# Four weight-block sums per gate/up pair as accumulating DMAs in a two-layer decoder step

### What does this kernel compute?

```python
def swiglu(x, w_gu, w_down):            # D_MODEL = 1024, D_FF = 2816
    gu = x @ w_gu
    return (jax.nn.silu(gu[..., :D_FF]) * gu[..., D_FF:]) @ w_down
...
    x = x + 0.5 * swiglu(rms_norm(x, p['ffn1_norm'][l]), p['ffn1_w_gu'][l], p['ffn1_w_down'][l])
    ...   # mixer: RG-LRU in layer 0, sliding-window attention in layer 1
    x = x + 0.5 * swiglu(rms_norm(x, p['ffn2_norm'][l]), p['ffn2_w_gu'][l], p['ffn2_w_down'][l])
```

### Which lines change?

Pair 0 keeps its sums on VectorE (`first_x14`, `first_sums`). For every other pair, SyncE loads the first up block a second time, into the place of X1. GpSimd then issues three DMAs that add one raw block, or two, to another in SBUF: X1 and X4 in one (512 KB), then X2, then X3 (256 KB each). Each waits for the one before; X2 also waits for the residue of A11 and A12, which it overwrites. `block_sums` is called at five places of GpSimd's program, between its other work.

```diff
@@ load_pair, on SyncE
+                if g:
+                    sp.dma_start(pair_raw(g, R_X1), up_row[:, 0:BW].unsqueeze(1)).then_inc(pair_landed[g % 2], 16)
@@ on ScalarE
             def hi_a(g):
-                act.wait_ge(pair_landed[g % 2], 32 * (g // 2 + 1))
+                act.wait_ge(pair_landed[g % 2], pair_in(g))
...
             def hi_x12(g):
-                act.wait_ge(x2_made, g + 1)
+                act.wait_ge(*((x2_made[g % 2], added(g)) if g else (first_x2_made, 1)))
...
             def hi_x43(g):
-                act.wait_ge(x3_made, g + 1)
+                act.wait_ge(*((x3_made[g % 2], added(g)) if g else (first_x3_made, 1)))
@@ on VectorE: sum_x14 and sum_x23 and their calls go; for pair 0 alone:
+            def first_sums():
+                dve.wait_ge(first_x14_made, 1)
+                dve.wait_ge(a_lo_made, 1)
...
+            def first_x14():
+                dve.wait_ge(pair_landed[0], pair_in(0))
...
@@ window, on VectorE
                 lo_a22(g)
                 if g + 1 < g1:
-                    sum_x14(g + 1)
                     lo_a(g + 1)
...
                 if g + 1 < g1:
-                    sum_x23(g + 1)
                     lo_x12(g + 1)
@@ on GpSimd
+            def add_x14(g):
+                pool.wait_ge(pair_landed[g % 2], pair_in(g))
+                pool.dma_start(pair_raw(g, R_X1, 2), pair_raw(g, R_A22, 2), accum_op=ALU.add).then_inc(x14_made[g % 2], 16)
+            def add_x2(g):
+                pool.wait_ge(x14_made[g % 2], added(g))
+                pool.wait_ge(a_lo_made, g + 1)
+                pool.dma_start(pair_raw(g, R_A11), pair_raw(g, R_X1), accum_op=ALU.add).then_inc(x2_made[g % 2], 16)
+            def add_x3(g):
+                pool.wait_ge(x2_made[g % 2], added(g))
+                pool.dma_start(pair_raw(g, R_A12), pair_raw(g, R_A11), accum_op=ALU.add).then_inc(x3_made[g % 2], 16)
+            def block_sums(g0, g1):
+                for g in range(g0, g1):
+                    add_x14(g)
+                    add_x2(g)
+                    add_x3(g)
+            block_sums(1, FT)
...
+            block_sums(FT, 2 * FT + 2)
...
+            block_sums(2 * FT + 2, 2 * FT + 3)
...
+            block_sums(2 * FT + 3, 3 * FT)
...
+            block_sums(3 * FT, 4 * FT)
```

More of the change, by code:

```diff
@@ L280, in build @@
         x43_lo_made = sem("x43_lo_made")
-        x14_made = sem("x14_made")
-        x2_made = sem("x2_made")
-        x3_made = sem("x3_made")
+        x14_made = [sem(f"x14_made{i}") for i in range(2)]
+        first_x14_made = sem("first_x14_made")
+        first_x2_made = sem("first_x2_made")
+        first_x3_made = sem("first_x3_made")
+        x2_made = [sem(f"x2_made{i}") for i in range(2)]
+        x3_made = [sem(f"x3_made{i}") for i in range(2)]
         p1_done = sem("p1_done")
@@ L465, in sample_place, with pair_in, added @@
             return sample_cols(a)[64 * h2:64 * h2 + 64, 4 * g:4 * g + 4]
+        def pair_in(g):
+            return 48 * (g // 2 + 1) - 16 * (g % 2 == 0)
+        def added(g):
+            return 16 * ((g + 1) // 2)
         def pairs_of(f, c):
@@ L1455, in lo_x43 @@
                 sub(gv(g_lo, X4, 2), pair_raw(g, R_A21, 2, 3), gv(g_hi, X4, 2).bitcast(F32), x43_lo_made)
[L1457 to L1471, removed]
+            def first_sums():
+                dve.wait_ge(first_x14_made, 1)
+                dve.wait_ge(a_lo_made, 1)
+                nc.vector.tensor_tensor(pair_raw(0, R_A11), pair_raw(0, R_X1), pair_raw(0, R_A11),
+                                        ALU.add).then_inc(first_x2_made, 1)
+                dve.wait_ge(first_x2_made, 1)
+                nc.vector.tensor_tensor(pair_raw(0, R_A12), pair_raw(0, R_A11), pair_raw(0, R_A12),
+                                        ALU.add).then_inc(first_x3_made, 1)
+            def first_x14():
+                dve.wait_ge(pair_landed[0], pair_in(0))
+                nc.vector.tensor_tensor(pair_raw(0, R_X1, 2), pair_raw(0, R_A21).broadcast_to([P, 2, BW]),
+                                        pair_raw(0, R_A22, 2), ALU.add).then_inc(first_x14_made, 1)
             def gate_sum(g):
@@ L1550, in first_windows @@
                 lo_a22(g + 1)
-                sum_x14(g + 2)
-                sum_x23(g + 2)
                 hid_lo(g, 0)
@@ L1590, in ffn @@
                         elif m == 5:
-                            sum_x14(g1)
                             lo_a(g1)
-                            sum_x23(g1)
                         elif m == 6:
@@ L1693, in mixer_out @@
                         prep_next(j)
-                    if m == 6:
-                        sum_x23(g)
                     if m == KD - 1:
@@ L1712, in mixer_out @@
                         add_square(m, stat)
-                    if m == 4:
-                        sum_x14(g)
                 prep_next(j0 + KD - 1)
@@ L1993, in _ @@
                 if i == 0:
-                    sum_x14(0)
+                    first_x14()
                     lo_a(0)
-                    sum_x23(0)
+                    first_sums()
                 if i == 1:
```

### What did one profiled run look like?

One profiled execution on the slowest core, in us unless ns is written; L12 is line 12 of the kernel. 1 busy time (PEld: TensorE's weight loads), 2 busy tenths in 40 slices (PEclk: granted clock), 3 DMA queues, 4 the chain that ended last, 5 costly groups with the idle time before them and its releaser, 6 DMA issues.

```text
span 1985.0 us, 35099 instructions
## 1 busy us (share of the span) xinstructions
PE 1953.0 (98%) x14489; PEld 1928.4 (97%) x14489; DVE 1495.6 (75%) x2150; ACT 962.9 (49%) x1507; POOL 58.6 (3%) x80
## 2 busy tenths in 40 slices
PE   6999999999999999999999999999999999999998
PEld 6999999999999999999999999999988999999998
DVE  7869669678889688588797884895476796875974
ACT  7536335337756345245554452453265663552542
POOL 0000000002200000000000000000010000000000
PEclk9999999999999999999999999999999999999999
DMA  3322222322222223223212322233200122232221
GB/s 140 110 80 107 86 86 86 107 75 80 81 88 85 83 88 110 92 87 107 75 69 86 107 86 86 89 115 107 84 22 1 65 102 90 87 107 69 102 96 59
DMA packets 55152, 172.70 MB, mean 87 GB/s; under 512 B 6320, under 2 KB 12752, under 8 KB 54976
## 3 DMA queue, kind: packets, MB, share of 16 engines
q1 hardware_dynamic: 52624, 165.50, 24.2%
q0 software_dynamic: 784, 3.04, 0.4%
q10 hardware_dynamic: 1584, 1.90, 0.3%
HBM read 167.72 MB, written 3.69 MB: 86 GB/s over the span
## 4 chain that ended last, share of the span: by engine, by line
PE 89%; DVE 6%; ACT 2%; issue 2%; ACTq 0%; POOL 0%; POOLq 0%; DVEq 0%
PE ps L591 45%; PE ps L564 39%; DVE gw L1430 1%; PE ps L825 1%; PE ps L850 1%; PE ps L932 1%; PE ps L835 1%; DVE raw L1460 1%; DVE rstd L1681 1%; DVE gw_f L1764 0%; PE ps L690 0%; DVE w_lo L1430 0%; DVE raw L1467 0%; ACT xs_hi L1150 0%; ACT w_hi L986 0%
## 5 line engine op out<-in xcount | busy, mean ns | idle before, releaser
L591 PE MATMUL ps<-xs_hi,gw 128*128 128x288 f32 x4928 | 995.5, 296 | 19.0 <-DVE gw L1430 15.8
L591 PEld LDWEIGHTS ps<-xs_hi,gw 128*128 128x128 f32 x4928 | 794.9, 188 | 22.4 <-DVE gw L1430 17.1
L591 PE MATMUL ps<-xs_lo,gw 128*128 128x288 f32 x2464 | 727.8, 295 | 0.0
L591 PEld LDWEIGHTS ps<-xs_lo,gw 128*128 128x128 f32 x2464 | 463.4, 188 | 0.3
L1430 DVE TENSOR_TENSOR gw<-raw,gw 128x1024 fp32r<-128x1024 f32 (+1 forms) x352 | 382.3, 1089 | 51.5 <-ACT gw L1008 31.6
L564 PE MATMUL ps<-act_hi,w_hi 128*128 128x288 f32 x1648 | 352.8, 296 | 0.9 <-DVE w_lo L1430 0.7
L564 PE MATMUL ps<-act_lo,w_hi 128*128 128x288 f32 x1648 | 352.7, 296 | 0.0
L564 PE MATMUL ps<-act_hi,w_lo 128*128 128x288 f32 x1648 | 352.6, 296 | 0.0
L986 ACT ACTIVATE w_hi<-raw 128x1024 fp32r<-128x1024 f32 (+1 forms) x140 | 141.2, 1009 | 379.5 <-PE ps L564 375.8
L564 PEld LDWEIGHTS ps<-act_hi,w_hi 128*128 128x128 f32 x1648 | 265.4, 189 | 1.3 <-issue 1.3
L564 PEld LDWEIGHTS ps<-act_lo,w_hi 128*128 128x128 f32 x1648 | 265.5, 189 | 0.0
(11 more groups left out here) (210 smaller groups left out, 1987.0 us busy)
## 6 DMA issues: line engine op xcount, KB each, us to landing
raw<-w_gu SPq DMA_DIRECT2D x176, 512.0 KB, 4.1
raw<-w_dn SPq DMA_DIRECT2D x32, 512.0 KB, 3.6
raw<-w_dn SPq DMA_DIRECT2D x32, 384.0 KB, 3.2
raw<-w_dn SPq DMA_DIRECT2D x32, 320.0 KB, 3.0
raw<-w_rec SPq DMA_DIRECT2D x20, 512.0 KB, 3.3
raw<-w_dn SPq DMA_DIRECT2D x32, 192.0 KB, 3.1
raw<-w_out SPq DMA_DIRECT2D x8, 512.0 KB, 3.3
raw<-w_q SPq DMA_DIRECT2D x8, 512.0 KB, 3.3
```

The lines of the kernel that those rows point to most:

```text
L591: ins = nc.tensor.matmul(ps[:, bank, 0:HT], gv(wt, w)[:, 0, p * P:(p + 1) * P], xb(xt, p, b)[:, 0, :], start=start and i == n == 0, stop=s ...
```

### What were the times without the change?

| what | value |
|---|---|
| median of 3 runs | 1984.52 us (1984.48 to 1984.69) |
| span of the profiled execution | 1985.0 us |
| PE busy | 1953.0 us (98%) |
| DVE busy | 1495.6 us (75%) |
| ACT busy | 962.9 us (49%) |
| POOL busy | 58.6 us (3%) |
| sum_x14 (L1460) on DVE, 88 times | 107.2 us |
| one sum_x14, and the two adds of sum_x23 (L1467, L1470) | 1.22, 0.68 and 0.69 us |
| moved by the DMA engines | 172.70 MB, 87 GB/s |

### What did the forecast say?

TensorE, busy for 1953.0 of 1985.0 us, was taken to bound the kernel. A ring of 13.4 us, 2.2 us over the pair's time, in some 64 turns adds 140 us: 2125 us, range 1995 to 2270.

### Faster or slower?

New time over old: 1.1777, so slower.

The kernel takes 2338.47 us (median of 3 runs, 2333.14 to 2341.49) against 1984.52 us before: a ratio of 1.1777 (95% interval 1.1761 to 1.1793), 354 us slower. The forecast was slower too, but with 2125 us and a range up to 2270 us: 140 us of loss where 354 us came.

A forecast was written before the change was run, and what follows sets the result against it.

The forecast's parts named there:

- VectorE's work is off the path: On VectorE, the 2.6 us of sums removed per pair free at most a few of TensorE's idle microseconds.
- X2 and X3 close a ring: From pair to pair, the second and third sums' transfers and the work between take 13.4 us, 2.2 us over the pair's time.
- The work that stays in the ring: ScalarE and VectorE work from the third sum's landing to the next pair's second sum being issued: 6.0 us.
- The length of the two transfers: Second and third sums by DMA: 3.5 to 4.5 us estimated for each, 3.7 us used; 5.2 us are left for both.
- an accumulating transfer is longer than a plain one: In the DMA sums, adding also reads the destination, one reason for 3.5 to 4.5 us against 3.0 us for a load.
- 64 of 76 turns show it: Inside chunks, some 64 of 76 pairs show the ring's 2.2 us, after slack in each chunk: 140 us.
- The way to the other side: Both DMA sums take under 2.6 us each, TensorE never waits, time stays at 1984 us; chance within 0.2%: 0.11.

### Why was the prediction right in kind and too small?

The main cause: the second and third weight-block sums (X2 and X3) became two DMA transfers, one behind the other, in a ring of waits that runs from each gate/up pair to the next, and X2 runs beside the load of a later pair's weights, which makes it 5.8 us long in place of 3.3. One turn of that ring went from 11.19 us to a median of 16.11 us. Over the 76 turns inside the chunks the ring made 309.7 us of the 346.1 us by which the profiled executions differ.

**That VectorE's work is off the path: right.** VectorE lost 209 us of work, TensorE had been busy for 1953.0 of 1985.0 us, and no time was won. With the first transfer alone (X1 and X4) on DMA, VectorE lost 90 us of work (1495.6 to 1405.3) and the kernel took 1987.11 us against 1984.64 us.

**That X2 and X3 close a ring: right.** The prediction said that X2 may only be issued when the residue of A11 and A12 is made, which waits, by ScalarE's fixed order, for X3 of the pair before. With X2 and X3 alone on DMA the kernel took 2266.96 us, although each of the two took only 3.3 us there (the sum of X1 and X4, 1.22 us, stood in the ring again); with X1 and X4 alone it took 1987.11 us. With all transfers kept and only the order on ScalarE and VectorE changed, so that the residue no longer waits for X3, it took 2204.88 us in place of 2338.47.

**The work that stays in the ring, put at 6.0 us: right.** From X3's landing to the issue of the next X2 it measured 6.3 us in the mean, of which some 0.5 us are the step from the residue to the issue; in the turn that the profile after shows it was 6.9 us.

**The length of the two transfers, put at 3.7 us each: this term failed.** In that turn they measured 9.0 us together, 5.7 us for X2 and 3.3 us for X3, where the prediction had 7.4 us; over all turns the medians were 5.8 and 3.3 us. X3 came out just under the prediction's own bounds of 3.5 to 4.5 us, X2 more than 1 us above them. The prediction named the load in flight, but gave it only a part of 0.7 us for each transfer. It takes some 2.5 us of X2: the load of 1.25 MB is issued at 351.61 and X2 at 353.26, so they share the DMA engines. With the load held until X2 had landed, X2 took 3.3 us, and X3, which then met the load, 7.4 us at the median (2444.97 us in all). The stretch goes with the load. With copies in place of additions X2 was 4.9 us long, again 2.5 us or so more than X3. A smaller term, the step from X2's landing to X3's issue (0.3 us), stood nowhere in the sum.

Behind this observation stands a statement of the Trainium skill. Its page "DMA: Bandwidth & Descriptors", section "SWDGE vs HWDGE vs iDMA", says that transfers issued by GpSimd and by SyncE feed different queues inside each DMA engine and that the engine takes them in turn. The trace agrees as far as it goes: in a turn with the load held back, neither went first. X3 took 8.6 us in place of 3.3, and the load's last 256 KB landed 8.2 us after their issue, where the median is 4.5 us with X1 and X4 alone on DMA.

**That an accumulating transfer is longer than a plain one: right.** X3 took 3.3 us as an addition and 2.3 us as a copy (medians), and with copies in place of all sums (the sums left out) the whole kernel took 2195.49 us, 143 us less. The same page of the Trainium skill, section "Anatomy of one DMA — SWDGE (gpsimd) path", fits a GpSimd transfer with 2.0 us and the bytes at 436 GB/s; an estimate from it is 2.6 us for 256 KB. X3's copy, at 2.3 us, is near it; for an addition, at 3.3 us without a load beside it, that fit is too short.

**That 64 of 76 turns show it: about right.** 68 of the 76 distances grew by more than 1 us and eight did not grow. What was too small is the size of one: 4.6 us in the mean of the 68, where the prediction had 2.2. Some 36 us more came outside the 76, most of it between two chunks, where nothing had been put.

**The way to the other side (transfers under 2.6 us each): did not occur.** No X2 or X3 inside the chunks for which ScalarE waited took less than 3.2 us in the kernel after.

**A loss that looks like a cause and is not one: TensorE's clock.** TensorE's matmuls took 107.5 us more of busy time: its granted clock fell to 0.50, the level of 1.2 GHz, behind a wait such as the one for the second snapshot (ScalarE's copy of a sum out of PSUM, which stands behind the split of X1 and X2). With 20 spare matmuls in that wait the mean granted clock rose from 0.952 to 0.982 and the kernel took 2347.50 us, no less. The slow products run beside the leg of the ring that goes through X3; in the turn of the profile after, the residue waited only 0.18 us more for what follows them. In the same way, freeing TensorE from the wait for X2 (that snapshot put ahead of the split) left 2336.94 us.

**What stays open.** No run has all sums on DMA and no load beside either X2 or X3, so the price of the load is an estimate: a turn of 14.63 us with X2 and X3 alone on DMA, less the 1.22 us of the sum of X1 and X4, is 13.4 us, and the change had 16.11. In the changed order, in which the residue does not wait for X3, the kernel with all transfers took 2204.88 us, and 2058.57 us with copies. In the latter a turn is 0.7 us longer than before the change, and TensorE waits for a residue that this order makes late. How much of the rest is the chain from load to X1 and X4 to X2 in one buffer, and how much is the crowd of transfers, was not taken apart. No order was found in which the DMA sums beat the kernel before, and with TensorE busy for 98% of the time there was little to win.

### What carries over to other kernels?

Before work moves from an engine to the DMA queues, find what waits for its result and what its inputs wait for. If the two close a ring from one step to the next, the transfer's whole latency counts in every step, however idle the queues are on average; the one sum pair that stood outside the ring (X1 and X4) cost 0.1% here, the two inside it 14%. Price a transfer from a row in which it runs beside what will run beside it: the same 256 KB addition took 3.3 us alone, 5.8 us with a load issued some 1.7 us ahead of it, and 7.4 us in the run where X3 was issued right behind the load (medians).

### What did the hardware show beyond that?

Additions in DMA moved about half as many bytes per us as loads at a like busy share, as the profile counts them (each added byte once). The kernel after, in windows of 1 us (span, busy of PE, PEld, DVE, ACT and POOL, granted clock, DMA share, GB/s):

```profile
354.00:355.00 1.00, 1.00 (x9) 1.00 (x9) 0.00 (x0) 0.00 (x0) 0.12 (x1) 1.00 1.11 406
...
358.00:359.00 1.00, 0.00 (x0) 0.00 (x0) 0.00 (x0) 0.05 (x1) 0.00 (x0) 1.00 0.24 41
359.00:360.00 1.00, 0.00 (x0) 0.00 (x0) 0.00 (x0) 1.00 (x2) 0.79 (x2) 0.77 0.00 0
...
363.00:364.00 1.00, 1.00 (x6) 1.00 (x6) 0.38 (x1) 1.00 (x3) 0.00 (x0) 0.50 1.05 197
...
367.00:368.00 1.00, 1.00 (x10) 1.00 (x9) 0.82 (x2) 1.00 (x2) 0.00 (x0) 1.00 0.00 0
```

At 354 the load is in flight, with X2 joining it: 406 GB/s. In the kernel before, a microsecond with loads alone (304 to 305) moved 401 GB/s at a share of 1.00. At 363 only the addition of X1 and X4 is in flight: 197 GB/s at a DMA share of 1.05. The same rows show TensorE's clock: after a wait of 3.16 us, from 357.29 to 360.45, the granted clock is 0.50, the level of 1.2 GHz, while the engine works without a gap (6 matmuls per us), and by 367 it is back at 1.00 (10 per us). And an addition kept GpSimd longer than a copy at the issue: 0.86 us against 0.54 us for 256 KB.
